# Token sums of the gate scheme made between the gatings of the Fourier stage

## The edit

The sums t3 and t2 are made from `h` directly between the gatings of the Fourier groups 0 and 1; ScalarE rounds them in group 2, and VectorE makes their rests before the gating of group 2. The sum t1 is made before the gating of group 3, when the last Fourier matmul is done. The sum t4 stays after the stage, with the rests of t1 and t4. t2 is now t3 plus a quarter of `h` and t4 is taken from t2's rounded part and rest, so VectorE has three operations for t3, two for t2, three for t1 and three for t4, eleven where it had ten. TensorE's waits follow the new order, t3 before t2.

```diff
@@ -549,13 +549,12 @@
                     else:
                         pe.wait_ge(tile_free[0], uses_of[0])
                         pe.wait_ge(tile_free[1], uses_of[1])
-                        pe.wait_ge(t_lo, l * 4 + 1)
+                        pe.wait_ge(t_lo, l * 4 + 2)
                 if name == "P7":
                     if p:
                         pe.wait_ge(s_sum, sum_at(l, "C12", p - 1))
                     else:
                         pe.wait_ge(tile_free[2], uses_of[2])
-                        pe.wait_ge(t_lo, l * 4 + 2)
                 if name == "P2":
                     pe.wait_ge(s_snap, snap_at(l, "P1", p))
                 if name == "P5":
@@ -1389,6 +1388,10 @@
                                    .rearrange("p (a b) -> p a b", a=2), ACT.Copy).then_inc(c_ri_s, 1)
                 act.wait_ge(c_mm, g1 * 5 + 5)
                 act.activation(c_ri[:, CTX, :], ps[:, 7, 0:256], ACT.Copy).then_inc(c_ri_s, 1)
+                if g == 2:
+                    act.wait_ge(t_sum, l * 4 + 2)
+                    act.activation(t3_hi[:, :, :], t3_f[:, :, :], ACT.Copy).then_inc(t_hi, 1)
+                    act.activation(t2_hi[:, :, :], t2_f[:, :, :], ACT.Copy).then_inc(t_hi, 1)
                 if g >= 2:
                     act.wait_ge(c_done, g1 - 1)
 
@@ -1454,15 +1457,9 @@
                         if (i, t) == (0, 2):
                             act.wait_ge(cond_in, 16 * (l + 1))
                             act.activation(cond_s[:, :, :], cond_b[:, :, :], ACT.Sigmoid).then_inc(cond_sig, 1)
-                        if (i, t) == (1, 0):
-                            act.wait_ge(t_sum, l * 3 + 1)
-                            act.activation(t2_hi[:, :, :], t2_f[:, :, :], ACT.Copy).then_inc(t_hi, 1)
-                        if (i, t) == (1, 1):
-                            act.wait_ge(t_sum, l * 3 + 2)
-                            act.activation(t3_hi[:, :, :], t3_f[:, :, :], ACT.Copy).then_inc(t_hi, 1)
                     act.drain()
                     act.sem_inc(g_ready, 1)
-                act.wait_ge(t_sum, l * 3 + 3)
+                act.wait_ge(t_sum, l * 4 + 4)
                 act.activation(h_hi[:, 0:4, HALF:T], t1_f[:, :, :], ACT.Copy).then_inc(t_hi, 1)
                 for i in range(2):
                     store(i)
@@ -1978,36 +1975,49 @@
                     dve.tensor_tensor(y_los[order][:, k, :], c_u[k][:, :], y_his[order][:, k, :].bitcast(F32),
                                       ALU.subtract).then_inc(y_lo_s, 1)
 
-            def token_sums(l):
-
-                hi = lambda k, c: h_hi[:, k:k + 4, c:c + HALF].bitcast(F32)
-                lo = lambda k, c: h_lo[:, k:k + 4, c:c + HALF].bitcast(F32)
+            token_hi = lambda k, c: h_hi[:, k:k + 4, c:c + HALF].bitcast(F32)
+            token_lo = lambda k, c: h_lo[:, k:k + 4, c:c + HALF].bitcast(F32)
+
+            def third_and_second(l):
+
                 dve.wait_ge(y_out, 16 * (l * 8 + 8))
-                dve.wait_ge(c_fin, (l + 1) * HEADS * 3)
-                dve.tensor_tensor(part3[:, :, :], hi(0, HALF), hi(0, 0), ALU.subtract)
-                dve.tensor_tensor(t3_f[:, :, :], lo(0, HALF), lo(0, 0), ALU.subtract)
-                dve.drain()
-                dve.tensor_tensor(t1_f[:, :, :], part3[:, :, :], t3_f[:, :, :], ALU.add)
-                dve.drain()
-                dve.tensor_tensor(t2_f[:, :, :], hi(4, HALF), t1_f[:, :, :], ALU.subtract)
-                dve.drain()
-                dve.tensor_tensor(t2_f[:, :, :], t2_f[:, :, :], lo(4, HALF), ALU.add).then_inc(t_sum, 1)
-                dve.tensor_tensor(part3[:, :, :], hi(4, HALF), hi(0, HALF), ALU.subtract)
-                dve.tensor_tensor(t3_f[:, :, :], lo(4, HALF), lo(0, HALF), ALU.subtract)
+                dve.tensor_tensor(part3[:, :, :], token_hi(4, HALF), token_hi(0, HALF), ALU.subtract)
+                dve.tensor_tensor(t3_f[:, :, :], token_lo(4, HALF), token_lo(0, HALF), ALU.subtract)
                 dve.drain()
                 dve.tensor_tensor(t3_f[:, :, :], part3[:, :, :], t3_f[:, :, :], ALU.add).then_inc(t_sum, 1)
-                dve.tensor_tensor(t4_f[:, :, :], hi(4, 0), t2_f[:, :, :], ALU.subtract)
-                dve.drain()
-                dve.tensor_tensor(t4_f[:, :, :], t4_f[:, :, :], lo(4, 0), ALU.add).then_inc(t_sum, 1)
-                low = ((t2_lo, t2_f, t2_hi), (t3_lo, t3_f, t3_hi))
-                for i, (dst, whole, top) in enumerate(low):
+                dve.drain()
+                dve.tensor_tensor(t2_f[:, :, :], token_hi(0, 0), t3_f[:, :, :], ALU.add)
+                dve.drain()
+                dve.tensor_tensor(t2_f[:, :, :], t2_f[:, :, :], token_lo(0, 0), ALU.add).then_inc(t_sum, 1)
+
+            def third_and_second_low(l):
+
+                for i, (dst, whole, top) in enumerate(((t3_lo, t3_f, t3_hi), (t2_lo, t2_f, t2_hi))):
                     dve.wait_ge(t_hi, l * 4 + i + 1)
                     dve.tensor_tensor(dst[:, :, :], whole[:, :, :], top[:, :, :].bitcast(F32),
                                       ALU.subtract).then_inc(t_lo, 1)
-                dve.wait_ge(t_hi, l * 4 + 3)
-                dve.tensor_tensor(h_lo[:, 0:4, HALF:T], t1_f[:, :, :], hi(0, HALF), ALU.subtract).then_inc(t_lo, 1)
+
+            def first_sum(l):
+
+                dve.wait_ge(c_fin, (l + 1) * HEADS * 3)
+                dve.tensor_tensor(t1_f[:, :, :], token_hi(0, HALF), token_hi(0, 0), ALU.subtract)
+                dve.drain()
+                dve.tensor_tensor(t1_f[:, :, :], t1_f[:, :, :], token_lo(0, HALF), ALU.add)
+                dve.drain()
+                dve.tensor_tensor(t1_f[:, :, :], t1_f[:, :, :], token_lo(0, 0), ALU.subtract).then_inc(t_sum, 1)
+
+            def fourth_and_lows(l):
+
+                dve.drain()
+                dve.tensor_tensor(t4_f[:, :, :], token_hi(4, 0), t2_hi[:, :, :].bitcast(F32), ALU.subtract)
+                dve.drain()
+                dve.tensor_tensor(t4_f[:, :, :], t4_f[:, :, :], t2_lo[:, :, :].bitcast(F32), ALU.subtract)
+                dve.drain()
+                dve.tensor_tensor(t4_f[:, :, :], t4_f[:, :, :], token_lo(4, 0), ALU.add).then_inc(t_sum, 1)
                 dve.wait_ge(cond_sig, l + 1)
                 dve.tensor_tensor(cond_b[:, :, :], cond_b[:, :, :], cond_s[:, :, :], ALU.mult).then_inc(cond_silu, 1)
+                dve.wait_ge(t_hi, l * 4 + 3)
+                dve.tensor_tensor(h_lo[:, 0:4, HALF:T], t1_f[:, :, :], token_hi(0, HALF), ALU.subtract).then_inc(t_lo, 1)
                 dve.wait_ge(t_hi, l * 4 + 4)
                 dve.tensor_tensor(t4_lo[:, :, :], t4_f[:, :, :], t4_hi[:, :, :].bitcast(F32),
                                   ALU.subtract).then_inc(t_lo, 1)
@@ -2148,9 +2158,14 @@
                 for g in range(HEADS):
                     if g + 1 < HEADS:
                         butterflies(l, g + 1)
+                    if g == 1:
+                        third_and_second(l)
+                    elif g == 2:
+                        third_and_second_low(l)
+                    elif g == 3:
+                        first_sum(l)
                     gated(l, g)
-
-                token_sums(l)
+                fourth_and_lows(l)
                 gates_summed(l)
                 for order, br in enumerate(BRANCHES):
                     merge(l, order, br)
```

## The computation

```python
for l in range(DEPTH):
    h = rms_norm(x, norm_g) * (1.0 + scale) + shift          # 1152 tokens, 1024 channels
    qa, ffa, fba, ia, za, qb, kb, vb, zb, uc, zc, gts = split(h @ w_in)
    y_a = rms_norm(hgrn2(...)) * silu(za)
    y_b = rms_norm(diff_attention(...)) * silu(zb)
    y_c = fourier_mix(uc) * silu(zc)
    g = sigmoid(gts)                                         # 3 x 1024 gate channels
    merged = g[0] * (y_a @ w_br_a) + g[1] * (y_b @ w_br_b) + g[2] * (y_c @ w_br_c)
    x = x + gate * (merged @ w_out)
```

## The kernel as it stood

| | before |
|---|---|
| median of 3 runs (lowest to highest) | 3079.29 us (3077.92 to 3079.4) |
| profiled execution: its own time | 3078.94 us |
| its span in the trace | 3077.1 us |
| busy: PE, DVE, ACT, POOL | 2962.0, 1697.9, 1090.1, 946.9 us |
| share of PE in the chain that ended last | 88% |
| share of POOL in it | 3% |
| PE's waits put down to L2005 (t2's rest) | 20.7 us in 2 times |

### Profiler output for the unedited kernel

How to read it: one execution, slowest core, us unless ns; L and a number is a source line. 1 busy time by engine, 2 the same in 40 slices (tenths; PEclk the granted TensorE clock), 3 DMA queues, 4 the chain that set the end, 5 groups by cost and what they waited for, 6 DMA issues and landing times.

```text
span 3077.1 us, 45563 instructions
## 1 busy us (share of the span) xinstructions
PE 2962.0 (96%) x18800; PEld 2869.9 (93%) x18800; DVE 1697.9 (55%) x2122; ACT 1090.1 (35%) x2000; POOL 946.9 (31%) x632
## 2 busy tenths in 40 slices
PE   7999999999999899999979999999999998999999
PEld 4999998999999899999979999999999998999999
DVE  5645765666541876446247555765665337443551
ACT  5334345656542211111043344466655422111010
POOL 1211111111111888534322111111111128664441
PEclk9999999999999999999999999999999999999999
DMA  5111111111111344544210111111110122334441
GB/s 219 33 34 40 39 43 55 36 40 44 38 42 36 130 164 172 191 172 152 88 45 28 32 39 46 58 47 37 34 44 31 56 80 94 120 136 181 153 146 73
DMA packets 73982, 249.75 MB, mean 81 GB/s; under 512 B 8880, under 2 KB 16176, under 8 KB 71984
## 3 DMA queue, kind: packets, MB, share of 16 engines
q1 hardware_dynamic: 41232, 142.50, 14.1%
q10 hardware_dynamic: 32544, 104.34, 9.4%
HBM read 184.41 MB, written 54.00 MB: 77 GB/s over the span
## 4 chain that ended last, share of the span: by engine, by line
PE 88%; DVE 4%; POOL 3%; ACT 2%; issue 1%; DMA 1%; DVEq 1%; ACTq 0%; SPq 0%; POOLq 0%
PE ps L499 49%; PE ps L577 15%; PE ps L750 4%; PE ps L653 4%; PE ps L726 2%; PE ps L727 2%; PE ps L737 2%; POOL w_lo L973 1%; PE ps L687 1%; POOL w_hi L971 1%; PE ps L790 1%; DVE h_hi L2096 1%; PE ps L792 1%; DVE b_kl L1880 1%; PE ps L710 1%
## 5 line engine op out<-in xcount | busy, mean ns | idle before, releaser
L499 PE MATMUL ps<-h_hi,w_hi 128*128 128x384 f32 x2592 | 885.6, 342 | 17.9 <-DVE h_lo L1698 13.9
L991 POOL CAST w_hi<-w_raw 128x1024 fp32r<-128x1024 f32 (+1 forms) x156 | 157.1, 1007 | 1953.6 <-PE ps L499 1923.3
L499 PE MATMUL ps<-h_hi,w_lo 128*128 128x384 f32 x2208 | 741.3, 336 | 0.0
L499 PE MATMUL ps<-h_lo,w_hi 128*128 128x384 f32 x2208 | 741.1, 336 | 0.0
L499 PEld LDWEIGHTS ps<-h_hi,w_hi 128*128 128x128 f32 x2592 | 489.0, 189 | 22.6 <-issue 22.1
L499 PEld LDWEIGHTS ps<-h_hi,w_lo 128*128 128x128 f32 x2208 | 417.0, 189 | 1.1 <-issue 0.6
L499 PEld LDWEIGHTS ps<-h_lo,w_hi 128*128 128x128 f32 x2208 | 416.2, 189 | 0.0
L993 POOL TENSOR_TENSOR w_lo<-w_raw,w_hi 128x1024 fp32r<-128x1024 f32 (+1 forms) x156 | 380.7, 2440 | 12.5
L1902 DVE TENSOR_REDUCE stat<-ps 128x1 f32<-128x1152 f32 (+1 forms) x144 | 178.1, 1237 | 189.0 <-PE ps L727 188.2
L577 PE MATMUL ps<-h_hi,w_hi 128*128 128x288 f32 x704 | 152.2, 298 | 7.8 <-ACT stage L1479 3.3
L750 PEld LDWEIGHTS ps<-b_wt,b_v 128*128 128x128 f32 x1168 | 135.8, 191 | 24.1 <-ACT b_wt L1327 24.1
(11 more groups left out here) (308 smaller groups left out, 5945.1 us busy)
## 6 DMA issues: line engine op xcount, KB each, us to landing
w_raw<-in_w_full SPq DMA_DIRECT2D x128, 512.0 KB, 3.7
g_keep<-stage ACTq DMA_DIRECT2D x48, 576.0 KB, 2.8
g_ring<-g_keep SPq DMA_DIRECT2D x48, 576.0 KB, 4.0
ada_late<-in_ada_late ACTq DMA_DIRECT2D x32, 512.0 KB, 3.7
c_u<-y_keep ACTq DMA_DIRECT2D x24, 576.0 KB, 7.7
pair_raw<-in_w_full SPq DMA_DIRECT2D x24, 512.0 KB, 4.6
w_raw<-in_w_half SPq DMA_DIRECT2D x48, 256.0 KB, 2.9
ada_group<-in_ada_first SPq DMA_DIRECT2D x8, 1024.0 KB, 16.4
```

Source lines behind the costliest of these rows:

```text
L499: mm = pe.matmul(ps[:, bank, 0:TILE], w[:, slot, k, :], r[:, k, cols_of(t)], start=(k == 0 and i == 0), stop=(k == kt - 1 and i == 2))
L991: pool.tensor_copy(w_hi[:, slot, 0:kt, :], raw).then_inc(w_hi_done, 1)
```

## Expected

The prediction took GpSimd's chain, slowed by VectorE's sums, to bound the gate stage, and TensorE the Fourier stage. Per layer 17.5 less 2.5 gives 15 us, 30 for two: 3079 - 30 = 3049 us, range 3043 to 3061.

## Measured

Change in run time: -0.91%.

The changed kernel takes 3048.84 us (median of 4 runs, 3048.17 to 3050.66) beside 3078.61 us for the kernel before on the same chip: a ratio of 0.9909, 95% interval 0.9895 to 0.9923. The profiled execution's span went from 3077.1 to 3046.4 us.

What follows compares the result with a forecast made beforehand.

Steps and rivals of the forecast that it cites:

- 15 us a layer: Gate stage: 17.5 us sooner start of P3 less 2.5 us for what is left; 30 us for two layers.
- What bounds the stage: Gate stage: the chain ending last runs over GpSimd, 1015.09 to 1064.22; VectorE's sums slow its split, 3.47 against 1.29 us.
- the sum: One layer: P1 ends at 1030.6, then P6, P7, P2, P5, next P1 take 16.1 us; P3 at 1046.7, not 1064.2.
- upper bound of 17.5 us a layer: Gate stage: P3 starts 17.5 us sooner if five products of 3.2 us run back to back after P1.
- 2.5 us for what would be left to wait for: Gate stage, taken off the 17.5 us a layer for waits that stay before P3.
- Both reasons that the prediction gave for the 2.5 us: t1's and t4's rests still run beside GpSimd's splits; P3 waits for VectorE's sum behind the late modulation rows.
- Hidden in the Fourier stage: Nine long VectorE operations moved there stay hidden, as TensorE bounds; at most 1 us for ScalarE's two copies.
- The other side, 3085 us: GpSimd stays near 3.47 us a split, moved sums delay the Fourier stage some 3 us a layer; slower given 0.02.

## Review

### Why the prediction came out right

The prediction was 3049 us, from 15 us a layer; measured were 3048.8 us, and 15.5 and 15.9 us a layer.

**The main cause.** Nine of VectorE's long operations left the gate stage. With nine subtractions of the same size put back there, and the sums t2 and t3 still made early, the kernel took 3076.8 us beside 3078.7 for the kernel before: the gain was gone. What TensorE was waiting for by name, the rest of t2 (10.35 us before P6), was not what the time hung on.

**What bounds the stage: half right.** The prediction took GpSimd as the bound, since the chain that ended last ran over it up to 1064.2 us, and VectorE's load as what slowed it. The slowing is real: GpSimd's two-operand step took 1.3 us alone and 3.5 beside VectorE, and with three subtractions put into the changed kernel only where VectorE stood idle, P3 started 36.5 us after GpSimd began the stage instead of 33.6 (3052.95 us, about 4 more by the medians). But a second path ended almost together with the first: VectorE's queue, through t1's rest and the product for the conditioning, into ScalarE's copy of P1, which P2 waits for, and on to the sum that P3 waits for (`stage` of L2081). In the kernel before:

```profile
1051.58 0.50 PE L577 MATMUL ps<-h_hi,w_hi 128*128 128x288 f32 x2 [1.92 <-ACT stage L1479]
...
1062.47 0.76 DVE L2081 TENSOR_TENSOR stage<-ps,stage 128x576 f32<-128x576 f32 x1
```

With VectorE's load in the stage, P2 of the first layer started at 1051.6 us in the kernel before; at 1051.0 with t2 and t3 early and the load put back; at 1050.3 with GpSimd's rests of six weight pieces left out of the kernel before; and at 1050.5 with both edits. So VectorE's queue holds P2 whether GpSimd is relieved or not. Leaving out those rests in the kernel before gave only 6.6 us (3078.7 to 3072.2 us), and with the load put back as well the kernel took 3075.05 us. GpSimd's path was still the later of the two: the sum for P3 was ready at 1063.23 us and P3 started, with its weights, at 1064.22, 1.0 us later; in the second layer that was 3.6 us (2580.49 and 2584.14). VectorE's path alone kept most of the old time in these runs. GpSimd's, which ran without a wait from 1015.09 to 1064.22 us in the kernel before, would by that chain have kept it too, though no run tested this alone. The change gained all of it because it relieved both. Reading one chain as the bound was the weak step. It did no harm to the sum, which asked only how soon five products could follow P1; but that sum took for granted that ScalarE's copy would be ready for P2, and that the change saw to this too (t1's rest began at 1029.6 us instead of 1043.6) was luck.

**The sum, term by term.** An upper bound of 17.5 us a layer, by products of 3.2 us back to back, less 2.5 us for what would be left to wait for. What was left was 2.07 us in the first layer and 0.7 in the second, before P3, for GpSimd's split. Both reasons that the prediction gave for the 2.5 us are there in the first layer: a cast beside t1's rest took 2.90 us and a split's second operation beside t4's rest 3.48 us, and the sum on VectorE, behind the late modulation rows (rows of the modulation that VectorE sums up between the products), was ready 0.3 us before P3 started at 1048.10:

```profile
1047.05 0.76 DVE L2091 TENSOR_TENSOR stage<-ps,stage 128x576 f32<-128x576 f32 x1
```

In the second layer the upper bound by the same working is 16.5 us, and with 0.7 us left the two layers come out alike, at 15.4 and 15.8 us. The 15.5 us of the first layer are the waits, 10.35 + 1.92 + 1.31 - 2.07 = 11.5 us, and 4.0 us for products that ran slower: before, P6 and P7 took 1051.58 - 1.92 - 1040.98 = 8.7 us where two at 3.2 us take 6.4, and the three products behind them 11.3 us instead of 9.7; the mean granted clock was 0.69 to 0.83 in the stretches between 1032 and 1061 us, and after, it was 1.00, the level of 2.4 GHz. The prediction had this term without naming it, by pricing the products at the full clock.

**Hidden in the Fourier stage: right.** TensorE was busy 114.0 of 114.0 us there before and after; VectorE's busy time rose by 26.5 us and ScalarE's by 3.8, and GpSimd began the gate stage no later (1014.5 us instead of 1015.1; the 0.6 us stand already at 933 us, ahead of the moved work).

**The other side, 3085 us:** it needed GpSimd to stay near 3.5 us beside the late modulation rows and the Fourier stage to be held up. Beside those rows GpSimd's step took 2.1 us, and nothing was held up.

What GpSimd's pace alone would cost, at its full lateness with VectorE's queue on time, was not measured; only two partial cases were, about 4 us (three subtractions where VectorE stood idle) and about 6 us (the sum t1 put back into the gate stage, 3054.75 us).

### What to carry to other kernels

A wait on an operand names the last semaphore, and the chain that ended last names one path; before pricing a stage by either, ask when the other engines' paths would have ended, since a change pays only as far as it shortens all those that end near together. Work moved to a stretch where its engine idles was free here, since nothing there waited behind it (TensorE stayed busy 114.0 of 114.0 us), and it paid twice, since it had also slowed an engine beside it. An upper bound by TensorE's own products, back to back at the full clock, less the waits that stay, was the sum that held.

### What the runs showed of the hardware

VectorE's operations on two arrays and GpSimd's operations slowed each other in these runs. A subtraction of 128x2304 took 2.55 us beside an idle GpSimd, 2.81 us in a run of GpSimd's casts and about 3.5 us in a run of its two-operand steps, while these went from 1.3 to 3.5 us. The casts, which read one array, went from 0.6 to between 2.6 and 2.9 us. With nine subtractions put back and six of GpSimd's rests left out, the chain shows identical subtractions meeting first the two-operand steps (to 1032 us) and then the casts:

```profile
1031.22 3.46 DVE spare L2016
...
1034.76 2.81 DVE spare L2016
```

On this the Trainium skill, in "SBUF — State Buffer", section "Who interferes with whom", says that a VectorE instruction with two SBUF inputs contends with a GpSimd instruction that reads SBUF, since its second input comes through the shared read interface. The traces agree in that both sides are slowed, 2.55 to 3.5 us and 1.3 to 3.5 us. One in turn after the other would take 2.55 + 1.3 = 3.85 us; by that estimate a little of the two still overlaps.

Where TensorE's idle time fell set which products ran at the lower clock, in a pair of runs. P2 started at 1050.3 us in the kernel before with GpSimd's rests left out (3072.17 us), and at 1050.5 us in the changed kernel with those rests left out and VectorE's load put back (3075.05 us); the 72 matmuls from P2 to P3 took 9.9 us in the first and 12.1 in the second. In the first, TensorE stood idle 9.7 us before P6 and only 0.5 us before P2. P6 ran at a granted clock of 0.50 (1.2 GHz), which cost little, as P2 had to wait for ScalarE's copy in any case, and the clock of the next stretch was full:

```profile
1050.00:1060.00 10.00, 9.72 (x72) 9.61 (x72) 9.14 (x11) 0.79 (x2) 7.75 (x4) 1.00 0.52 163
```

In the second, it stood idle 4.3 us before P6 and 7.1 us just before P2:

```profile
1050.00:1060.00 10.00, 9.47 (x53) 9.50 (x54) 8.78 (x11) 1.03 (x2) 6.25 (x3) 0.70 0.42 156
```

The products behind P2 ran at a mean clock of 0.70 there (0.50 up to 1056 us, 1.00 from there), 53 matmuls in 10 us instead of 72. In the changed kernel the wait of 2.07 us left the clock at 1.00; with t1 put back, a wait of 3.4 us brought the mean of 1030 to 1041 us to 0.84.
